# Dilated and memory attention of one layer moved into the stage of their projections

**Profiler page.** The page is one execution under the profiler, slowest core; times in us unless marked ns, Lnnn a source line. Parts: engine busy times, 40 slices in busy tenths (PEclk is TensorE's granted clock), DMA queues, the critical chain, the costliest instruction groups (busy, mean ns, idle before and its releaser), DMA issues.

```text
span 1969.5 us, 26469 instructions
## 1 busy us (share of the span) xinstructions
PE 1657.8 (84%) x11211; PEld 1022.8 (52%) x11211; DVE 589.9 (30%) x1532; ACT 365.7 (19%) x830; POOL 110.6 (6%) x118
## 2 busy tenths in 40 slices
PE   6998879976667777999887767687689999899998
PEld 4746854533333333755545333353368884548864
DVE  2694633211111111772320111111143050510372
ACT  1113213100000001323310100000111121311181
POOL 1000000100000001000010000000100000000040
PEclk9998998978898788999898988898899999999999
DMA  9978226999999999766599999999994444055200
GB/s 375 371 233 312 71 87 273 427 428 429 428 428 429 428 427 417 281 245 257 226 427 423 427 429 428 423 428 427 426 332 138 149 151 146 15 153 202 97 1 33
DMA packets 137176, 582.35 MB, mean 296 GB/s; under 512 B 28060, under 2 KB 39428, under 8 KB 111240
## 3 DMA queue, kind: packets, MB, share of 16 engines
q1 hardware_dynamic: 110288, 555.34, 70.0%
q0 software_dynamic: 6208, 15.68, 2.3%
q10 hardware_dynamic: 20600, 10.21, 1.9%
HBM read 571.41 MB, written 13.11 MB: 297 GB/s over the span
## 4 chain that ended last, share of the span: by engine, by line
PE 51%; DMA 39%; DVE 4%; issue 2%; ACT 2%; PEld 1%; PEldq 0%; SPq 0%; ACTq 0%; DVEq 0%
DMA ring<-in_exp_w_dram 34%; PE bank L788 14%; PE bank L939 6%; PE bank L775 5%; PE bank L2302 5%; PE bank L2693 3%; DMA ring<-in_even_w_in_dram 3%; PE bank L2363 2%; PE bank L2679 2%; DMA ring<-in_hawk_w_mem_kv_dram 1%; PE bank L2308 1%; PE bank L2168 1%; PE bank L3541 1%; PE bank L3560 1%; PE bank L3518 1%
## 5 line engine op out<-in xcount | busy, mean ns | idle before, releaser
L2302 PE MATMUL bank<-ring,hidden_room 128*32 128x512 f32 x2008 | 288.4, 698 | 175.5 <-DMA ring<-in_exp_w_dram 173.2
L788 PE MATMUL bank<-hT,ring 128*128 128x256 f32 x1344 | 297.1, 383 | 4.8 <-DMA ring<-in_even_w_in_dram 2.5
L788 PEld LDWEIGHTS bank<-hT,ring 128*128 128x128 f32 x1344 | 256.8, 192 | 42.6 <-issue 3.9
L2302 PEld LDWEIGHTS bank<-ring,hidden_room 128*32 128x32 f32 x2008 | 63.9, 120 | 327.4 <-DMA ring<-in_exp_w_dram 167.3
L2564 DVE COPY hidden_room<-bank 128x512 f32<-128x512 f32 x64 | 44.3, 692 | 526.9 <-PE bank L2302 526.9
L2363 PE MATMUL bank<-ring,hidden_room 128*32 128x256 f32 x1984 | 152.1, 458 | 46.4 <-DMA ring<-in_exp_w_dram 33.1
L2308 PEld LDWEIGHTS bank<-kc,hidden_room 128*128 128x128 f32 x1024 | 129.0, 198 | 68.8 <-issue 61.4
L2308 PE MATMUL bank<-kc,hidden_room 128*128 128x32 f32 x1024 | 136.5, 278 | 3.0 <-DVE hidden_room L2564 1.6
L2471 ACT COPY hidden_room<-bank 128x512 f32<-128x512 f32 x64 | 37.5, 586 | 477.7 <-PE bank L2302 477.7
L2363 PEld LDWEIGHTS bank<-ring,hidden_room 128*32 128x32 f32 x1984 | 71.2, 126 | 96.6 <-issue 55.7
L775 PE MATMUL bank<-ring,hT 128*128 128x512 f32 (+2 forms) x288 | 116.1, 563 | 0.0
(11 more groups left out here) (620 smaller groups left out, 1858.3 us busy)
## 6 DMA issues: line engine op xcount, KB each, us to landing
ring<-in_exp_w_dram SPq DMA_DIRECT2D x187, 2048.0 KB, 26.8
ring<-in_ada_w_dram SPq DMA_DIRECT2D x24, 2048.0 KB, 16.1
ring<-in_hawk_w_in_dram SPq DMA_DIRECT2D x15, 2048.0 KB, 8.4
ring<-in_even_w_in_dram SPq DMA_DIRECT2D x7, 2048.0 KB, 21.5
ring<-in_gla_w_in_dram SPq DMA_DIRECT2D x6, 2048.0 KB, 18.9
ring<-in_nsa_w_in_dram SPq DMA_DIRECT2D x5, 2048.0 KB, 7.8
ring<-in_even_w_out_dram SPq DMA_DIRECT2D x2, 2048.0 KB, 14.0
expert_out<-kc POOLq DMA_DIRECT2D x8, 512.0 KB, 9.0
```

Source lines behind the costliest of these rows:

```text
L788: last = nc.tensor.matmul(pair[m // 2][0:rows, (m % 2) * T:(m % 2 + 1) * T], w[:, k, m * P:m * P + rows], src[:, k, :], start=(k == 0), st ...
L2302: last = nc.tensor.matmul(dst[quarters[k % NQ], :], own[:, q, k % 2, k // 2, :], w[k], start=(k < NQ), stop=(k >= KD - NQ))
```

**Starting point.**

| what | before |
|---|---|
| time, median of 3 | 1962.65 us (1960.96 to 1963.18) |
| the profiled execution's own time | 1971.21 us |
| its span | 1969.5 us |
| TensorE busy | 1657.8 us (84%) |
| VectorE busy | 589.9 us (30%) |
| ScalarE busy | 365.7 us (19%) |
| GpSimd busy | 110.6 us (6%) |
| chunks 12 to 14 of this layer's projection | 1627.6 to 1669.0 us |
| attention stage | 1669.0 to 1714.6 us |
| output projection's first matmul | 1714.63 us |

**Task.**

```python
def hawk_dilated_layer(x, mem, norm_g, w_in, ...):
    h = rms_norm_2(x, norm_g) @ w_in
    xa, za, q, k, v, zb, qm, zm = split_cols_2(h, HAWK_IN_SPLITS)
    ya = rg_lru(causal_depthwise_conv_2(xa, conv_w, conv_b), ga_w, ga_b, gx_w, gx_b, lam)
    nh = len(DIL_GROUPS) * DIL_HEADS
    shp = (b, s, nh, DIL_HEAD_DIM)
    yb = dilated_attention(q.reshape(shp), k.reshape(shp), v.reshape(shp)).reshape(b, s, DIL_WIDTH)
    ym = memory_attention(qm, rms_norm_2(mem, mem_norm_g), w_mem_kv)
    y = jnp.concatenate([ya * jax.nn.silu(za), yb * jax.nn.silu(zb), ym * jax.nn.silu(zm)], axis=-1)
    return x + (y.astype(x.dtype) @ w_out)

def memory_attention(q, mem_n, w_mem_kv):
    ...
    sc = jnp.einsum('bshd,bmhd->bhsm', q, k) * MEM_HEAD_DIM ** -0.5
    p = jax.nn.softmax(sc, axis=-1)
    o = jnp.einsum('bhsm,bmhd->bshd', p.astype(v.dtype), v)
```

**Modification.** Attention no longer has a stage of its own. The eight memory units become four units of two heads each, whose scores, turns and products run on TensorE between the matmuls of chunks 11 to 14 (four slots in a chunk, one ahead of each quarter); their exponentials read the scores from PSUM. The scores of the first two dilated units are made in chunk 14 as well, and the rest of the dilated units follows behind chunk 14 in the same stage, with scores four units ahead, four buffers for probabilities, and two for turned ones (in the tile of the projection's input). The normalization by the inverse sum goes from VectorE to GpSimd. The gate functions of ScalarE go from behind chunk 12 to behind chunk 11, and the recurrence's input shares the tile of the probabilities.

```diff
--- before.py
+++ after.py
@@ -766,12 +766,14 @@
                     ins.then_inc(vector_steps.up(), 1)
                     dve.wait_ge(vector_steps.sem, vector_steps.n)
-        def project_tokens(pe, c, pair, src):
+        def project_tokens(pe, c, pair, src, between=None):
             w = slot(c)
             n = chunks[c][1]
             for t in range(TT):
                 for k in range(KD):
+                    if between and k % 4 == 0 and 2 * t + k // 4 in between:
+                        between[2 * t + k // 4](pe)
                     last = nc.tensor.matmul(pair[t][:, 0:n], src[:, k, t * P:(t + 1) * P], w[:, k, :],
                                             start=(k == 0), stop=(k == KD - 1))
             return last
@@ -2983,148 +2985,172 @@
                         work.scale(dve, 1)
                         work.keep(dve, 1)
-        def attention_stage(units, depth=2):
...
-        def memory_units(qT, kT, v, yT, gate, tile0):
...
+        def dilated_work(units, probs, stat, gate_ready, dist_in):
+            n, AHEAD = len(units), 4
+            mem = sum(unit["memory"] for unit in units)
...
+            def score(u, s):
+                if u < mem:
+                    return bank[6 + s][:, 0:T]
+                return bank[2 * (u % 2) + s // 2][:, (s % 2) * T:(s % 2) * T + units[u]["keys"]]
...
+            def turned_tile(u, i):
+                if u < mem:
+                    return bank[6][:, i * P:(i + 1) * P]
+                return bank[4 + i // 3][:, (i % 3) * P:(i % 3 + 1) * P]
+            def turned_part(u):
+                if u < mem:
+                    return probs[:, 3, :, :].rearrange("p s k -> p (s k)")[:, 0:512]
+                return turned_rows[:, (u % 2) * 768:(u % 2 + 1) * 768]
+            def acc(u):
+                return bank[7][:, 0:P] if u < mem else bank[6 + u % 2][:, 0:P]
+            def scores(pe, u):
+                if u == mem + 3 or mem + 4 <= u:
+                    pe.wait_ge(shifted.sem, shifted.at(u - 1))
+                elif u == mem + 2:
+                    pe.wait_ge(shifted.sem, shifted.at(mem + 1))
+                elif 0 < u < mem:
+                    pe.wait_ge(turned_in.sem, turned_in.at(u))
+                    pe.wait_ge(done.sem, done.at(u))
+                for s, (q, k, _, _) in enumerate(units[u]["segs"]):
+                    last = nc.tensor.matmul(score(u, s), q, k, start=True, stop=True)
+                last.then_inc(scored.up(), 1)
+            def turn(pe, u):
+                pe.wait_ge(normal.sem, normal.at(u + 1))
+                if u > mem:
+                    pe.wait_ge(turned_in.sem, turned_in.at(u))
+                for i, (s, b, _) in enumerate(blocks(u)):
+                    last = nc.tensor.transpose(turned_tile(u, i), kept(u)[:, s, b * P:(b + 1) * P], ident)
+                last.then_inc(turned.up(), 1)
+            def add_up(pe, u):
+                pe.wait_ge(turned_in.sem, turned_in.at(u + 1))
+                if u == mem + 1:
+                    pe.wait_ge(done.sem, done.at(mem))
+                elif u > mem + 1:
+                    pe.wait_ge(done.sem, done.at(u - 1))
+                part = turned_part(u)
+                if u < mem:
+                    for b in range(TT):
+                        for s in range(2):
+                            v = units[u]["segs"][s][3][b]
+                            i = 2 * s + b
+                            last = nc.tensor.matmul(acc(u)[s * HD:(s + 1) * HD, :], v, part[:, i * P:(i + 1) * P],
+                                                    start=(b == 0), stop=(b == TT - 1), skip_group_check=True)
+                else:
+                    bl = blocks(u)
+                    for i, (_, _, v) in enumerate(bl):
+                        last = nc.tensor.matmul(acc(u), v, part[:, i * P:(i + 1) * P], start=(i == 0), stop=(i == len(bl) - 1))
+                last.then_inc(summed.up(), 1)
+            def tensor(pe):
+                for u in (mem + 2, mem + 3):
+                    scores(pe, u)
+                for u in range(mem, n + 1):
+                    if u < n:
+                        turn(pe, u)
+                    if u > mem:
+                        add_up(pe, u - 1)
+                    if u + AHEAD < n:
+                        scores(pe, u + AHEAD)
+            def lower(dve, u):
+                dve.wait_ge(scored.sem, scored.at(u + 1))
+                if u < mem:
+                    for s in range(2):
+                        ins = nc.vector.tensor_reduce(low[:, 2, s:s + 1], score(u, s), AX.X, ALU.max, negate=True)
+                    ins.then_inc(shifted.up(), 1)
+                    return
+                if u == mem:
+                    dve.wait_ge(dist_in.sem, dist_in.n)
+                d = kept(u)
+                for s, (_, _, bias, _) in enumerate(units[u]["segs"]):
+                    ins = nc.vector.scalar_tensor_tensor(d[:, s, :], bias[0][:, 0:units[u]["keys"]], -float(bias[1]), score(u, s), ALU.mult, ALU.add)
+                ins.then_inc(vector_steps.up(), 1)
+                dve.wait_ge(vector_steps.sem, vector_steps.n)
+                nc.vector.tensor_reduce(low[:, u % 4, 0:1], d, AX.XY, ALU.max, negate=True).then_inc(shifted.up(), 1)
...
+            def weigh(dve, u):
+                at, m = stat_slot(u)
+                dve.wait_ge(exped.sem, exped.at(u + 1))
+                nc.vector.reciprocal(weight[:, at, 0:m], total[:, at, 0:m]).then_inc(weighed.up(), 1)
+            def out_of(dve, u):
+                dve.wait_ge(summed.sem, summed.at(u + 1))
+                if u in (0, mem):
+                    dve.wait_ge(gate_ready.sem, gate_ready.at(2 if u else 1))
+                dst, gate = units[u]["out"]
+                nc.vector.tensor_tensor(dst, acc(u), gate, ALU.mult).then_inc(done.up(), 1)
+            def vector(dve):
+                for u in range(mem, n + 1):
+                    if mem + 2 <= u + 2 < n:
+                        weigh(dve, u + 2)
+                    if u > mem:
+                        out_of(dve, u - 1)
+                    if u + AHEAD < n:
+                        lower(dve, u + AHEAD)
+            def exps(act, u):
+                at, m = stat_slot(u)
+                act.wait_ge(shifted.sem, shifted.at(u + 1))
+                if u < mem:
+                    for s in range(2):
+                        ins = nc.scalar.activation(kept(u)[:, s, :], score(u, s), ACT.Exp, bias=low[:, at, s:s + 1], accum_out=total[:, at, s:s + 1])
+                else:
+                    ins = nc.scalar.activation(kept(u), kept(u), ACT.Exp, bias=low[:, at, 0:1], accum_out=total[:, at, 0:1])
+                ins.then_inc(exped.up(), 1)
+            def keep_turned(act, u):
+                act.wait_ge(turned.sem, turned.at(u + 1))
+                part, count = turned_part(u), len(blocks(u))
+                if u < mem:
+                    nc.scalar.copy(part, bank[6][:, :]).then_inc(turned_in.up(), 1)
+                    return
+                for b in range(count // 3):
+                    ins = nc.scalar.copy(part[:, 384 * b:384 * (b + 1)], bank[4 + b][:, 0:384])
+                ins.then_inc(turned_in.up(), 1)
+            def scalar(act):
+                exps(act, mem + 2)
+                for u in range(mem, n):
+                    keep_turned(act, u)
+                    if u + 3 < n:
+                        exps(act, u + 3)
+            def gpsimd(pool):
+                for u in range(n):
+                    at, m = stat_slot(u)
+                    pool.wait_ge(weighed.sem, weighed.at(u + 1))
+                    d = kept(u)
+                    wide = weight[:, at, 0:m].unsqueeze(2).to_broadcast([P, len(units[u]["segs"]), units[u]["keys"]])
+                    nc.gpsimd.tensor_tensor(d, d, wide, ALU.mult).then_inc(normal.up(), 1)
...
-                    st_lru = st_a.enter_context(ExitStack())
-                    raw = sb(st_lru, "lru_raw", [P, KD, T + CONV - 1])
+                    probs = sb(st_a, "seg_probs", [P, 4, 3, T])
+                    stat = sb(st_a, "seg_stat", [P, 4, 3, 2])
+                    raw = probs[:, :, :, :].rearrange("p u s k -> p (u s k)")[:, 0:KD * (T + CONV - 1)].rearrange("p (m t) -> p m t", m=KD)
...
-                    tensor_work, scalar_work, vector_work = recurrence_work(st_lru, yT, za, raw, room)
-                    scalar_work[12] = silu_of(zb, mq[:, 2:4, :])
+                    tensor_work, scalar_work, vector_work = recurrence_work(st_a, yT, za, raw, room)
                     room_free, dist_in = scalar_work[10], signal("operands_in")
                     def load_distances(act):
                         room_free(act)
                         act.dma_start(dist, dists[:, 0:CD_NSA].rearrange("p (n t s) -> p n t s", n=3, t=TT)).then_inc(dist_in.up(16), 16)
-                    def distances_in(act):
-                        act.wait_ge(dist_in.sem, dist_in.n)
-
-                    scalar_work[10] = load_distances
```

(86 more changed lines are left out.)

138 lines of the change are left out of this document (17 added, 121 removed).

**Predicted.** TensorE was taken to bound chunks and attention stage; 35.3 us of work plus waits of 1.4, 1.8 and 2 made 40.5 us against 45.6, a gain of about 5, so 1957.5 us, between 1953.0 and 1961.8.

**Effect.** New time over old: 0.9931, so faster.

| what | before | after |
|---|---|---|
| time, median of 6 | 1962.91 us (1960.96 to 1965.86) | 1950.57 us (1947.31 to 1955.47) |
| span of the profiled execution | 1969.5 us | 1951.2 us |
| the stretch from key chunk 8's first matmul to the output projection's first | 142.25 us | 128.32 us |
| from there to the end | 254.87 us | 254.93 us |

The changed kernel is faster: the ratio to the one before is 0.9931, 95% interval 0.991 to 0.9952, or 12.3 us by the medians. The two spans differ by 18.3 us, but 4.4 us of that arises ahead of the changed code (key chunk 8 begins at 1572.38 us before and at 1567.95 us after), and nothing behind it. The change is therefore read on the stretch, which holds all of it: 13.93 us shorter. That is not the 5 us that were forecast.

The account below looks back on a forecast made before the run.

Parts of the forecast that it names:

- In the chunks TensorE never pauses, so what is put there adds its full length: Value chunks: TensorE busy 41.39 of 41.40 us, so work put between those matmuls adds its full length.
- The 2 us of waits expected inside the chunks: Memory units in chunks: softmax chain about half a microsecond longer than a 3.45 us slot, for three of four units.
- The change removes no matmul, so TensorE's 35.3 us stay: Attention stage behind the value chunks, 45.63 us long: TensorE's 35.31 us of work stay, as no matmul goes.
- eight of them at 12.5: Memory heads: about 1.57 us of TensorE each, some 12.5 us for eight, which move into the chunks.
- Waits of 10.3 us shrink to 5.2: Attention stage: of TensorE's 10.3 us of waiting, 1.4 (last eviction), about 1.8 (end) and about 2 us (chunks) stay.
- 1.4 were expected: Start of the attention stage: TensorE's 1.4 us wait behind the last eviction is kept.
- the 1.8 us set for it: End of the attention stage: last copy, product and stage boundary have nothing behind them, about 1.8 us of waiting.
- Long units are bound by TensorE: Long dilated units: four dilated units in flight should leave them bound by TensorE; no separate size given.
- The rival, units held some 3 us each in in-order queues: Memory units: ScalarE and GpSimd queues add 12 us; stretch 50.5 us, kernel 1967.5; chance of slower by over 0.2%: 0.11.

**Why the prediction had the direction and missed the size.**

**What was forecast and what came.** Forecast were 1957.5 us, a gain of 5; measured were 1950.57 us, a gain of 12.3 by the medians, below the range's lower end of 1953.0. In the stretch that holds the change the gain is 13.93 us. The miss there is 8.8 us: 6.3 us of TensorE work that was held to be fixed, and 2.5 us of waiting that was held to stay.

**The main cause.** In the kernel before, TensorE waited for ScalarE's copies of turned probabilities (6.7 us) and worked 131.93 us in the stretch; the change took away most of the waits, by a new order of the dilated units and by placing the memory units between the chunks' matmuls, and it took away work, above all by running neighbouring memory heads side by side. Three parts of the change, each undone alone in the changed kernel, have these prices on the 128.32 us stretch:

| part undone | stretch, us | price, us |
|---|---|---|
| order of the dilated units on TensorE and VectorE (scores issued one unit earlier against the turn, product behind the next turn instead of ahead of it) | 135.30 | 6.98 |
| neighbouring heads in one memory unit (pairs of the same half instead) | 131.74 | 3.42 |
| inverse sums multiplied on GpSimd (on VectorE instead) | 130.00 | 1.68 |

The largest part is the order of the dilated units: with the old one put back, TensorE waited 7.0 us for copies again. Whether the earlier scores or the later product carries it, no run separates. The two kernels without memory units agree: their stretches are 128.92 us before and 120.10 after, 8.82 us for the dilated units, and order and GpSimd add up to 8.66. The memory units cost 13.33 us before and 8.22 after; of these 5.11 us pairing is 3.42, and 1.7 are left over, which likely go with their place between the chunks' matmuls. Together these are 13.8 of the 13.93 us. The prices come from one profiled execution each: by the times of whole kernels, the intervals of these three overlap with that of the change, so those times do not rank the parts. The second buffer for turned probabilities, the scores made early in the last chunk, the earlier gate functions and the maxima and exponentials that read scores straight from PSUM were not undone alone.

How this reads in the traces: in the kernel before, TensorE's and then ScalarE's timeline around one long unit (start, us, line, operands, and in brackets the idle time before and its end):

```profile
1677.85 1.46 PE L3027 MATMUL bank<-dil_kT,dil_qT 128*128 128x256 f32 x6
...
1679.82 0.49 PE L3045 MATMUL bank<-kc,seg_probs 128*128 128x128 f32 x3
...
1682.90 0.94 PE L3038 MATMUL bank<-seg_probsT,dil_v_gates 128*128 128x128 f32 x6 [1.29 <-ACT seg_probsT L3108]
```

```profile
1681.46 0.94 ACT L3099 ACTIVATE seg_probs<-seg_probs,seg_stat 128x768 f32<-128x768 f32 x1 [2.92 <-DVE seg_stat L3066]
1682.30 0.19 ACT L3099 ACTIVATION_READ_ACCUMULATOR seg_probs<-seg_probs,seg_stat 128x1 f32 x1
1682.39 0.46 ACT L3108 COPY seg_probsT<-bank 128x384 f32<-128x384 f32 x1
```

The turn ends at 1680.31 us, but its copy starts at 1682.39, right behind an exponential that waited 2.92 us for its maximum; the scores behind that exponential had been issued only at 1677.85, and VectorE's bias and maximum lay between. The product at 1682.90 waits 1.29 us for the copy. After the change, ScalarE's pair of steps and TensorE's scores behind that exponential and product behind that copy look like this:

```profile
1681.31 0.94 ACT L3123 ACTIVATE seg_probs<-seg_probs,seg_stat 128x768 f32<-128x768 f32 x1 [1.30 <-DVE seg_stat L3090]
1682.15 0.19 ACT L3123 ACTIVATION_READ_ACCUMULATOR seg_probs<-seg_probs,seg_stat 128x1 f32 x1
1682.24 0.46 ACT L3133 COPY hT<-bank 128x384 f32<-128x384 f32 x1
```

```profile
1677.60 1.56 PE L3034 MATMUL bank<-dil_kT,dil_qT 128*128 128x256 f32 x6 [0.37 <-DVE seg_stat L3090]
...
1683.92 0.83 PE L3062 MATMUL bank<-hT,dil_v_gates 128*128 128x128 f32 x6
```

ScalarE's order is the same in both kernels, each copy behind the exponential of the unit two ahead. But the copy now starts only 0.45 us after its turn (1681.79 by TensorE's timeline), since TensorE issues the scores behind that exponential one unit earlier against the turn; and TensorE does the last unit's product, another unit's scores and the next turn (1681.62 to 1683.9 us) before it needs this copy.

**"In the chunks TensorE never pauses, so what is put there adds its full length": right, and a little more than the full length.** From 1567.95 to 1674.13 us it worked all of 106.18 us; the memory pieces show 6.6 us, but with the memory units left out the stretch was 8.22 us shorter. The 2 us of waits expected inside the chunks did not come. They had been estimated from a softmax chain half a microsecond longer than a slot of 3.45 us. The slot was about right (3.54 us from the end of the scores to the turn), but the chain behind the scores took 3.25 us, not some 3.95. The kernel before shows 0.42 us for such a reduction and 0.51 for such an exponential; two of each, 0.15 for the inverse and 1.04 on GpSimd add up to about 3.05 us, so the estimate could have been worked out.

**"The change removes no matmul, so TensorE's 35.3 us stay": this step failed.** The count stayed, the time fell from 131.93 to 125.59 us in the stretch, which also holds 96.6 us of chunks. A memory head of 64 had been priced at the 1.57 us that it took in the kernel before, and eight of them at 12.5; the four pairs take 6.6 us, 1.66 each. With pairs whose heads lie in the same 64 partitions TensorE works 3.41 us more for the same matmuls. The Trainium skill, "TensorE: Matmul & The Clock Gate", Part 3 "Packing small matmuls — row/col tiling", says that matmuls at different tile positions run concurrently in the array, and that the position must match the operands' start partitions; the traces agree (four score instructions in 0.70 us where two took 0.70). The diff had it in plain sight: heads in the lower and the upper half, products alternating. Of the other 2.9 us of work, 1.7 lie in the dilated units (119.06 us of work before and 117.37 after, memory units left out) and 1.2 in the memory units; fewer turn-overs between kinds of matmul are the likely reason, which no run isolates.

**"Waits of 10.3 us shrink to 5.2": right in kind, too small.** They shrank to 2.73: 1.17 at the last eviction (1.4 were expected), 0.37 at one unit's scores and 0.44 at one turn (nothing was set for these), 0.65 at the stage boundary, with 0.1 spread elsewhere. Inside the chunks 2 us had been set and none came. The end was cheaper than the 1.8 us set for it, as the last product ran into the one before without a pause.

**"Long units are bound by TensorE": TensorE had no pause there, but neither had VectorE.** VectorE's timeline after the change shows its bias every 2.29 us, TensorE's own period there, with no pause between, so the trace does not tell which of the two sets the pace:

```profile
1679.20 1.08 DVE L3087 SCALAR_TENSOR_TENSOR seg_probs<-lru_za_dist,bank 128x256 f32<-128x256 f32 x3 [0.41 <-PE bank L3034]
...
1681.50 1.08 DVE L3087 SCALAR_TENSOR_TENSOR seg_probs<-lru_za_dist,bank 128x256 f32<-128x256 f32 x3
...
1683.79 1.08 DVE L3087 SCALAR_TENSOR_TENSOR seg_probs<-lru_za_dist,bank 128x256 f32<-128x256 f32 x3
...
1686.09 1.08 DVE L3087 SCALAR_TENSOR_TENSOR seg_probs<-lru_za_dist,bank 128x256 f32<-128x256 f32 x3
```

The multiplication, 0.62 us on VectorE for a long unit, takes GpSimd 1.47 us, and the change still gains 1.68 us by the move: with the multiplication back on VectorE the bias came every 2.90 us. The Trainium skill, "GPSIMD Engine Reference", section 4.1 "Engine selection", prefers VectorE for elementwise work, with GpSimd about twice as slow where two tensors are read. The durations point the same way, 1.47 us against 0.62 (on VectorE the inverse sum is a scalar for each partition, so the forms differ); which engine had time left decided here.

**The rival, units held some 3 us each in in-order queues: did not come** in the memory units, whose chain met every slot. The dilated units show what such a hold can cost: with scores made only two units ahead, behind the turn whose copy waits for them, TensorE waited 20.6 us for copies and the stretch took 161.13 us, in part at a lower clock (a mean of 0.65 over 53.8 us).

**What to carry to other kernels.**

Price small matmuls by where their operands lie, not by their count: here two heads of 64 in the two halves of the partitions took about the time of one (1.66 us against 1.57), standing next to each other in TensorE's order. When a wait names a copy, look at what stands ahead of it in that engine's queue, and when that one's input was issued; here ScalarE's order stayed, and what helped was TensorE's, with the scores issued earlier and the product later. Two buffers with the old order left the waits in place (7.0 us); whether the new order needs the second buffer was not tried. Work put between another stage's matmuls waited for nothing here, as its chain (3.88 us) was shorter than the time to its next piece (4.17 us).

**What the runs showed of the hardware beyond that.**

With the pairs put into the old attention stage alone, TensorE worked 3.92 of 5.86 us around the first memory products, then its granted clock fell to a mean of 0.53 for the next 7.06 us, and a pair's products took 1.12 us instead of 0.66. The output projection that followed did 28 matmuls in its first 13.64 us, at a mean clock of 0.87, where the kernel before did 32. In the same part of the kernel before, whose heads are not paired, with 11.66 of 14.60 us worked, the clock had stayed at 1.00. So in that run part of what the pairing saved, 2.55 us in the stretch, was lost again to the clock: about 1.7 us behind the stretch, and what it cost inside the stretch is not known.
